# First layer's scores of the 16 meta keys: high and low keys in one operand, two passes in place of three

**Profiler page.** How to read it: one execution, slowest core, us unless ns; L and a number is a source line. 1 busy time by engine, 2 the same in 40 slices (tenths; PEclk the granted TensorE clock), 3 DMA queues, 4 the chain that set the end, 5 groups by cost and what they waited for, 6 DMA issues and landing times.

```text
span 2825.9 us, 55288 instructions
## 1 busy us (share of the span) xinstructions
PE 2779.1 (98%) x21572; PEld 2700.2 (96%) x21572; DVE 2149.6 (76%) x2976; ACT 1379.8 (49%) x1814; POOL 278.9 (10%) x378
## 2 busy tenths in 40 slices
PE   8999999999999999999999999999999999999998
PEld 8899999999999999999999999899999999998898
DVE  7999999996664666667678889877775777777654
ACT  5444444445553443434353444633334666666444
POOL 0000000000000122111110100100000000000243
PEclk9999999999999999999999999999999999999999
DMA  6344444446554445454355634543333222222444
GB/s 252 124 149 143 142 149 143 142 143 245 230 196 179 163 160 176 158 177 153 118 181 182 204 123 159 198 143 128 135 120 136 90 101 97 90 101 97 175 176 171
DMA packets 99880, 434.43 MB, mean 154 GB/s; under 512 B 12304, under 2 KB 13968, under 8 KB 76976
## 3 DMA queue, kind: packets, MB, share of 16 engines
q1 hardware_dynamic: 66768, 294.89, 29.6%
q0 software_dynamic: 32496, 135.65, 13.8%
q10 hardware_dynamic: 496, 2.24, 0.2%
HBM read 358.20 MB, written 74.53 MB: 153 GB/s over the span
## 4 chain that ended last, share of the span: by engine, by line
PE 85%; DVE 4%; ACT 2%; DMA 2%; issue 2%; POOL 0%; DVEq 0%; POOLq 0%; ACTq 0%; SPq 0%
PE mm L2750 18%; PE mm L2800 12%; PE mm L2878 10%; PE ax L2878 7%; PE ax L2750 6%; PE mm L3179 6%; PE ax L3179 4%; PE mm L3144 4%; PE ax L2974 3%; PE ax L3144 3%; PE ax L3019 2%; PE mm L3121 2%; PE ax L3121 2%; PE mm L2895 1%; PE ax L3213 1%
## 5 line engine op out<-in xcount | busy, mean ns | idle before, releaser
L2750 PE MATMUL mm<-xh,w_hi 128*128 128x264 f32 (+2 forms) x1376 | 368.8, 313 | 5.5 <-DVE w_lo L1637 3.5
L2750 PE MATMUL mm<-xl,w_hi 128*128 128x264 f32 (+2 forms) x1376 | 366.6, 311 | 3.0 <-DVE w_lo L1637 3.0
L2750 PE MATMUL mm<-xh,w_lo 128*128 128x264 f32 (+2 forms) x1264 | 345.6, 308 | 0.0
L2800 PE MATMUL mm<-xq,w_hi 128*128 128x264 f32 x2112 | 343.9, 284 | 0.5 <-DVE w_lo L1637 0.5
L1637 DVE TENSOR_TENSOR w_lo<-w_raw,w_hi 128x2048 fp32r<-128x2048 f32 x119 | 272.3, 2288 | 73.0 <-ACT w_hi L924 73.0
L2800 PEld LDWEIGHTS mm<-xq,w_hi 128*128 128x128 f32 x2112 | 293.6, 189 | 1.4 <-DVE w_lo L1637 0.6
L924 ACT ACTIVATE w_hi<-w_raw 128x2048 fp32r<-128x2048 f32 x119 | 227.7, 1913 | 110.9 <-PE mm L2750 83.8
L2750 PEld LDWEIGHTS mm<-xh,w_hi 128*128 128x128 f32 x1376 | 237.6, 188 | 20.6 <-DVE w_lo L1637 2.9
L2750 PEld LDWEIGHTS mm<-xl,w_hi 128*128 128x128 f32 x1376 | 234.8, 188 | 15.0 <-issue 3.3
L2878 PE MATMUL mm<-s,w_hi 128*128 128x264 f32 x1344 | 246.5, 284 | 2.1 <-DVE w_lo L1664 2.1
L2750 PEld LDWEIGHTS mm<-xh,w_lo 128*128 128x128 f32 x1264 | 220.5, 189 | 12.5
(11 more groups left out here) (506 smaller groups left out, 7484.6 us busy)
## 6 DMA issues: line engine op xcount, KB each, us to landing
w_raw<-in_slots_dram SPq DMA_DIRECT2D x240, 512.0 KB, 3.6
w_raw<-in_weights_dram SPq DMA_DIRECT2D x118, 1024.0 KB, 4.8
xm_scratch<-pad POOLq DMA_DIRECT2D x32, 264.0 KB, 3.1
xc_whole<-xc_scratch SPq DMA_DIRECT2D x8, 1056.0 KB, 7.4
xm_whole<-xm_scratch SPq DMA_DIRECT2D x8, 1056.0 KB, 4.9
qk_scratch<-qkv POOLq DMA_DIRECT2D x8, 1056.0 KB, 11.3
qk_whole<-qk_scratch POOLq DMA_DIRECT2D x8, 1056.0 KB, 6.5
xc_load<-xc_scratch POOLq DMA_DIRECT2D x32, 264.0 KB, 3.8
```

The lines of the kernel that those rows point to most:

```text
L2750: i = pe.matmul(ps[:, at:at + n], w, v[:, t0:t0 + n], start=first and k == 0, stop=last and k == 2)
L2800: i = pe.matmul(ps[:, t * BANK:t * BANK + HT], w[par_][:, k * P:(k + 1) * P], QUARTERS[t][k // HK][x][:, k % HK, :], start=k == 0 and a == ...
```

**Starting point.**

- median of 3 runs: 2828.78 us (2826.21 to 2835.28)
- profiled execution: 2827.41 us, span 2825.9 us
- TensorE busy: 2779.1 us, 98% of the span
- VectorE busy: 2149.6 us, 76%
- ScalarE busy: 1379.8 us, 49%
- GpSimd busy: 278.9 us, 10%
- granted TensorE clock: 0.999
- stretch 1045 to 1100 us (attention of one head): TensorE 55.00 us, VectorE 39.77 us busy

**Computes.**

```python
w = jnp.exp(dmat - m_t[..., None]) * jnp.einsum('bhtd,bhsd->bhts', q, k)
num = s_state[..., None] * jnp.einsum('bhtd,bhde->bhte', q, C) + jnp.einsum('bhts,bhse->bhte', w, v)
den = s_state * jnp.einsum('bhtd,bhd->bht', q, n) + jnp.sum(w, axis=-1)
h = num / jnp.maximum(jnp.abs(den), jnp.exp(-m_t))[..., None]
```

**Patch.** Before, the 16 meta keys took the three passes over queries, each with 16 columns of weights. Now VectorE writes `k_meta`, in which high keys stand in columns 0 to 15 and low keys in columns 32 to 47 (columns 16 to 31 hold other keys, whose scores nobody reads). A pass over the high queries with 48 columns gives high x high in rows 0 to 15 and low x high in rows 32 to 47; a pass over the low queries with 16 columns adds high x low to rows 0 to 15. VectorE then copies rows 32 to 47 to SBUF and adds rows 0 to 15, before the multiplication by `EW`. `k_meta` lies where `causal_add` was, so GpSimd makes that mask again before the second layer. Cut from the diff is the renaming of the semaphore `e_diag` to `e_rows` where it is declared.

```diff
@@ -60,6 +60,7 @@
     VZ_0 = B1_0 + 1 + 2 * PLAIN
     B2_0 = VZ_0 + 2 * BH
     AGAIN = KT - 2
+    M_LOW = 32
     BLOCKS = B2_0 + KT + AGAIN
     QK_PAIRS = BH - PLAIN
     Y_EARLY = 4
@@ -185,6 +186,9 @@
         sq_low = sb("sq_two_low", [P, 2 * T], F32R, sqs)
         sqs.close()
         sq = [sb(f"sq{i}", [P, T]) for i in range(2)]
+        keys_meta = ExitStack()
+        k_meta = sb("k_meta", [P, QT, M_LOW + META], F32R, keys_meta)
+        keys_meta.close()
         causal_add = sb("causal_add", [P, P])
         bf = sb("bf", [BH, 1])
         bg = sb("bg", [NG, 1])
@@ -597,8 +601,11 @@
             pool.affine_select(out=causal01[:, :], in_=causal01[:, :], compare_op=ALU.is_ge, fill=0.0, base=0,
                                pattern=[[1, P]], channel_multiplier=-1).then_inc(const_ready, 1)
 
-            pool.affine_select(out=causal_add[:, :], in_=causal_add[:, :], compare_op=ALU.is_ge, fill=-1e30,
-                               base=0, pattern=[[-1, P]], channel_multiplier=1).then_inc(const_ready, 1)
+            def make_causal_add():
+                pool.affine_select(out=causal_add[:, :], in_=causal_add[:, :], compare_op=ALU.is_ge, fill=-1e30,
+                                   base=0, pattern=[[-1, P]], channel_multiplier=1).then_inc(const_ready, 1)
+
+            make_causal_add()
 
             pool.memset(of_token[:, :], 1.0).then_inc(const_ready, 1)
             pool.wait_ge(const_ready, 9)
@@ -828,6 +835,9 @@
             for i in range(2):
                 pool.wait_ge(y_stored[i], 16 * AH * CT // 2)
             pool.wait_ge(y_ready, AH * CT)
+            pool.memset(causal_add[:, :], 0.0).then_inc(const_ready, 1)
+            pool.wait_ge(const_ready, 12)
+            make_causal_add()
             load_rest(0, 0)
             for f in range(2):
                 last = OUT_PAIRS - 1
@@ -1971,6 +1981,9 @@
             def low_qk(h):
                 dve.wait_ge(qk_hi, h + 1)
                 dve.tensor_tensor(flat(qkl[:, :, :]), flat(qk2[:, :, :]), flat(qkh[:, :, :]).bitcast(F32), ALU.subtract).then_inc(qk_lo, 1)
+                dve.tensor_copy(k_meta[:, :, 0:M_LOW], qkh[:, QT:2 * QT, 0:M_LOW].bitcast(F32)).then_inc(qk_lo, 1)
+                dve.wait_ge(qk_lo, h * 3 + 1)
+                dve.tensor_copy(k_meta[:, :, M_LOW:], qkl[:, QT:2 * QT, 0:META].bitcast(F32)).then_inc(qk_lo, 1)
 
             dve.wait_ge(gacc_ready, AH + 1)
             dve.tensor_scalar(gacc[0:NG, :], gacc[0:NG, :], bg[:, 0:1], None, ALU.add).then_inc(par_ready, 1)
@@ -2025,8 +2038,8 @@
                 dve.wait_ge(e_ready, h * 2 + 2)
                 for j, (s, n) in enumerate(S_TILES):
                     dg = EW[0:n, E_OFF[j]:E_OFF[j] + n]
-                    dve.tensor_tensor(dg, dg, causal01[0:n, 0:n], ALU.mult).then_inc(e_diag, 1)
-                dve.wait_ge(e_diag, h * NS + NS)
+                    dve.tensor_tensor(dg, dg, causal01[0:n, 0:n], ALU.mult).then_inc(e_rows, 1)
+                dve.wait_ge(e_rows, h * (NS + 2) + NS)
 
             def low_sum(h):
 
@@ -2060,7 +2073,12 @@
                     row = EW[0:n, E_OFF[j]:E_OFF[j + 1]]
                     src = ps[0:n, at:at + T - s]
                     if j == 0:
-                        row, src = two(row), halves(ps, HT, n)
+                        part = two(dn[0:META, :])
+                        dve.tensor_copy(part, halves(ps, HT, M_LOW + META)[M_LOW:, :, :]).then_inc(e_rows, 1)
+                        dve.wait_ge(e_rows, h * (NS + 2) + NS + 1)
+                        dve.tensor_tensor(part, part, halves(ps, HT, n), ALU.add).then_inc(e_rows, 1)
+                        dve.wait_ge(e_rows, h * (NS + 2) + NS + 2)
+                        row, src = two(row), part
                     dve.scalar_tensor_tensor(out=row, in0=src, scalar=float(DQK) ** -0.5, in1=row,
                                              op0=ALU.mult, op1=ALU.mult).then_inc(w_ready, 1)
                 for j in tiles:
@@ -2653,6 +2671,7 @@
                     low_w(B2_0 + 1, 1)
                     gate_z()
 
+            dve.wait_ge(const_ready, 13)
             head_b1(0, False, 0)
             with dve.Fori(1, BH - 1) as h:
                 head_b1(h, True, h - 1)
@@ -2996,7 +3015,7 @@
                 s, n = S_TILES[j]
                 ps, at0 = SCORES_AT[j]
                 if j == 0:
-                    pe.wait_ge(qk_lo, h + 1)
+                    pe.wait_ge(qk_lo, h * 3 + 3)
                     if isinstance(h, int) and h == 0:
                         pe.wait_ge(ot_ready, 2)
                     else:
@@ -3004,7 +3023,16 @@
                         pe.wait_ge(g_ready, h * CT)
                 if j == 3:
                     pe.wait_ge(w_ready, h * NS + 1)
-                for at, t0, w in (ALL if j == 0 else ((at0, s, T - s),)):
+                if j == 0:
+                    for at, t0, w in ALL:
+                        order = [(k, part) for k in range(QT) for part in ((qkh, qkl) if k < QT - 1 else (qkl, qkh))]
+                        for k, part in order:
+                            n = M_LOW + META if part is qkh else META
+                            i = pe.matmul(ps[0:n, at:at + w], k_meta[:, k, 0:n], part[:, k, t0:t0 + w],
+                                          start=k == 0 and part is qkh, stop=k == QT - 1 and part is qkh)
+                    i.then_inc(sc_done, 1)
+                    return
+                for at, t0, w in ((at0, s, T - s),):
                     for k in range(QT):
                         i = three_f32r(ps[0:n, at:at + w], qkh[:, QT + k, s:s + n], qkl[:, QT + k, s:s + n],
                                        qkh[:, k, t0:t0 + w], qkl[:, k, t0:t0 + w], k == 0, k == QT - 1)
```

More of the change, by code:

```diff
@@ L386, in hybrid_trunk @@
         (gsel_done, grow, gexp, a_tr, grow_stored, qk_loaded, v_loaded, negm_loaded,
-         floor_loaded, e_arg, e_ready, e_diag, sc_done, w_ready, ot_ready, pv_done, dn_ready,
+         floor_loaded, e_arg, e_ready, e_rows, sc_done, w_ready, ot_ready, pv_done, dn_ready,
          g_ready, sqg_ready, sumg_hi, sumg_lo, den_sum, den_hi, den_lo, sumg_done, th2_ready, mix_ready, gate2_ready, y_ready) = (
@@ L390, in hybrid_trunk @@
             "gsel_done", "grow", "gexp", "a_tr", "grow_stored", "qk_loaded",
-            "v_loaded", "negm_loaded", "floor_loaded", "e_arg", "e_ready", "e_diag", "sc_done",
+            "v_loaded", "negm_loaded", "floor_loaded", "e_arg", "e_ready", "e_rows", "sc_done",
             "w_ready", "ot_ready", "pv_done", "dn_ready", "g_ready", "sqg_ready", "sumg_hi", "sumg_lo", "den_sum",
```

**Effect.** About level: a run takes 0.37% more time than it did.

| | before | after |
|---|---|---|
| median | 2830.29 us (12 runs, 2826.21 to 2835.28) | 2839.72 us (12 runs, 2835.28 to 2847.66) |
| span of the profiled execution | 2825.9 us | 2837.1 us |
| granted TensorE clock | 0.999 | 0.996 |
| matmuls | 21572 | 21540 |
| VectorE busy | 2149.6 us | 2163.5 us |

The ratio is 1.0037, 95% interval 1.0029 to 1.0044: the kernel became about 9.4 us slower.

The account below looks back on a forecast made before the run. TensorE was taken as the limit in the first layer's attention. New stalls of about 8 to 10 us against 3.9 us saved made it 4 to 6 us slower: 2833 us, range 2825 to 2841.

Parts of the forecast that it names:

- The matmuls saved: First layer's attention, TensorE: 4 of 12 meta-key score matmuls go in each of 8 heads, saving 3.9 us in all.
- the 48-column weight load: TensorE, meta keys' scores: weight loads, wide or narrow, were claimed to hide behind the matmuls.
- The prediction's sum: First layer's attention: new stalls of about 8 to 10 us against 3.9 us saved on TensorE.
- The operations added: VectorE, between each head's scores and weights: a copy and an addition of 16x528, claimed to take 1.45 us.
- two early copies: VectorE, earlier in each head: two copies of the meta keys, put at perhaps 0.3 us together.
- The new waits: TensorE, at the next weight block: later VectorE and earlier TensorE use up all slacks but the first, stalling 8 to 10 us.
- The net: Whole kernel: new stalls less the saved matmuls were claimed to make it 4 to 6 us slower.
- The foreseen way to a faster kernel: VectorE fits the additions into idle time before the subtraction, or they come cheaper; no stall, 3.9 us kept, 2825 us.
- the mask rebuilt by GpSimd: GpSimd: rebuilding the causal mask was claimed to lie far from any consumer and cost nothing.

**Why the prediction was right, and where it was short.**

**The outcome.** 2833 us was foreseen, 2825 to 2841 us allowed, and 2839.72 us measured. That is near the upper end; the rise of 0.37% was given a chance of only 0.22 (slower by over 0.3%), against 0.73 for less than 0.3% either way. Direction and mechanism were right and the size was too small; that the time still fell inside the range is owed to the range's width.

**The main cause is shown.** The change made the kernel slower, 2839.72 against 2830.29 us (ratio 1.0037, interval 1.0029 to 1.0044), because VectorE's two new operations on the meta keys' scores, a copy and an addition of 16x528 taking 1.46 us together, stand right ahead of the subtraction that makes the low part of TensorE's next weight block. TensorE's waits on that subtraction in the attention of the first layer rose from 0.5 to 9.8 us. With the two operations alone taken out, which leaves out one part of these scores, the kernel took 2828.49 us; with all of the work kept and only the subtraction moved ahead of them, 2830.18 us; the kernel before took 2829.46 us beside these runs.

**The matmuls saved.** Foreseen: 4 of 12 matmuls of 264 columns in each of 8 heads, 0.12 us each, 3.9 us in all. The matmuls are gone (21572 to 21540), and the 48-column weight load costs nothing visible: once the two operations were out, four of the five heads without a wait were 0.37 to 0.49 us shorter than before, the other 0.20. But the saving is worth nothing in the changed kernel: with the three passes put back and VectorE's work kept it took 2838.16 us. The prediction's sum set this saving against waits that it had already lengthened by the same 0.48 us a head, and this was right.

**The operations added.** Foreseen: 1.45 us for the two and perhaps 0.3 us for two early copies. The two take 1.46 us; the early copies last 0.19 and 0.18 us. Counted from the head's first scores, VectorE's work on the meta keys' scores began 0.1 us later than before in the third and fifth heads and up to 0.6 us later in the second; how much of that is the copies and how much is other waiting of VectorE was not separated. The Trainium skill, page "VectorE: DVE Perf Modes", section on the TRN2 errata, gives (N+151)/0.96 ns for an fp32 addition of N columns; for 528 columns that makes an estimate of 0.71 us, and the trace has 0.69 us for the addition. That is for 16 partitions; operations over 128 partitions took 0.71 us, so the small number of rows makes them no cheaper.

**The new waits.** The slack of a head is the time from the subtraction's end to the moment when TensorE wants its result. Foreseen: slacks of 2.0, 0.7, 1.0, 1.5, 0.2, 1.0, -0.5 and 1.5 us by head (negative where TensorE already waited), turning into 8 to 10 us of stalls. Measured: 9.3 us more, in heads two to eight, roughly in the order of the slacks (0.91 and 0.55 us where the slack was 1.5, 1.72 where it was 0.2, 2.73 where it was -0.5). The mechanism and its size hold.

**Where it was short.** The net was put at 4 to 6 us and came out at 9.4. The failing step is the sum, in which a stall costs just its length. Two further terms belong in it. First, restarting: from the scores of the fourth head to those of the fifth the changed kernel took 63.44 us against 62.80; the wait of 0.91 less the 0.48 saved explains 0.43, so 0.21 us are left. In the second, third, fifth and sixth heads the same sum leaves 0.21, 0.28, 0.21 and 0.24 us. With 0.2 for the eighth head (an estimate) the six new stalls lose about 1.3 us this way. Most of it is the way in which a wait is counted, from the end of the last matmul: a matmul lasts 0.28 us while starts in a row lie 0.11 to 0.12 apart. In the third head the starts on either side of the wait lie 1078.58 - 1077.34 = 1.24 us apart, of which 0.96 is waiting and 0.11 the usual distance, so 0.17 is lost; this overlap has to be built up anew. The Trainium skill, page "TensorE: Matmul & The Clock Gate", section "Step-by-step: what each phase is for", says as much: the drain of one matmul overlaps the fill of the next, which an isolated one cannot hide; the trace agrees. Second, the clock: behind the seventh head's wait of 2.73 us it was granted at the lower level, and that head took 66.85 us against 63.50, 3.35 more, of which the wait, less the 0.48 us wait of before and the 0.48 us saved, explains 1.77. The rest, 1.6 us, goes to the clock (this head had its restart before as well). In the profiled run the first head, too, ran at the lower level behind its wait for ScalarE, 2.46 us: it took 63.81 us to the second head's scores against 62.81, though it saved 0.48, so 1.5 us. That wait is not on the subtraction and stood at 2.24 us before, so this fall is not shown to come from the change. Added up for the profiled pair: 9.3 of waits, 1.3 of restarts and 3.1 of clock, less 3.9 saved, make 9.8 us; the stage is 9.9 us longer.

**What stays open.** How much the clock costs over many runs is known only roughly. The mean granted clock of the 12 timed runs of the change is 0.9967, that of 24 runs of the kernel before, taken beside the experiments, 0.9976. If the share of the clock that is missing is lost time, that is 2.7 us more lost with the change (an estimate, uncertain by some 2 us, from the spread of the runs' clocks); among the 12 runs the time does rise by about 3 us for each 0.001 of clock. With it, the waits of 9.3 us, the restarts of 1.3 and this 2.7, less 3.9 saved, come to 9.4 us, the measured difference; given its uncertainty, so close an agreement is partly luck. With TensorE kept busy by eight idle matmuls ahead of each wait, the seventh head kept its clock and ran 2.3 us shorter, yet the kernel took 2841.21 us (ratio to before 1.0045, interval 1.0032 to 1.0059), no better than the change; over its five timed runs the granted clock was 0.9968 on average, no higher than with the change, so they are not shown to have kept the clock up over many runs. And with the two operations taken out, the 3.9 us saved on TensorE showed as only 1 us in the median, with an interval from -4.0 to +1.1; longer waits explain 1.0 us of the difference, the rest was not resolved. The foreseen way to a faster kernel, VectorE taking the operations in idle time, was tried by moving the subtraction ahead: it removed the loss and brought no gain, as 2.1 us of waits turned up elsewhere in the head, each with its restart. That the mask rebuilt by GpSimd costs nothing agrees with the kernel without the two operations, which kept it and was not slower than before; it was not tried by itself.

**What to carry to other kernels.**

Before taking matmul passes from a saturated engine at the price of work on another, read, repetition by repetition (here head by head), how long the other engine's result is ready before the saturated one asks for it; 0.2 to 1.5 us of slack did not carry 1.46 us of new work, though that engine was busy only 76% of the span. Where such a handover waits, a saving ahead of it is void, and reordering the other engine's work is worth more than either: one swap brought a kernel that was 9.4 us slower back to within 1 us of the time before. Add to each new stall about 0.2 us for the restart of the matmul pipeline, and look at the granted clock behind the longest one.

**What the runs showed of the hardware.**

A stall need not be long to be followed by the lower clock level. In the seventh head the granted clock fell behind waits of 2.73 and 1.88 us (the change, and three passes put back) and stayed at 1.00 behind 1.13 us (TensorE kept busy) and 1.06 us (without the two operations); with the change it also stayed at 1.00 behind the waits of 1.71 and 1.72 us in the second and fifth heads. In the first head waits of nearly one length went both ways: it fell behind 2.46 us (the change) and 2.43 us (subtraction first, and TensorE kept busy), and stayed up behind 2.44 us (three passes put back), 2.42 us (without the two operations) and 2.24 us (before). So the length of the wait alone does not tell, and a kernel with several such waits may meet this cost in one run and not in another: the granted clock of the 12 timed runs of the change lies between 0.994 and 0.998, and the run at 0.994 is the slowest (2847.66 us). The Trainium skill, page "TensorE: Matmul & The Clock Gate", section "What's actually happening", has the clock decided by an activity window that runs free of the kernel, so that the moment of the change varies from run to run; the two outcomes in the first head agree with it, and no run here shows the window itself.
